# A hybrid encoder layer on eight cores: each 1 MB weight unit stored as two blocks of 512 KB

## The chip, the cores and the metric

The kernel runs on the eight cores of one Trainium2 chip at once. Its time is that of the slowest core, in device microseconds (us). The time before is the median of three runs. A core has TensorE (PE; its weight loads are PEld), VectorE (DVE), ScalarE (ACT), GpSimd (POOL) and SyncE (SP), and sixteen DMA engines that bring data from the memory outside (HBM) into its SBUF of 128 partitions. The program on each core is the same; cores differ in their rows of `x` and their half of the output columns.

## The reference

One layer of an encoder with 256 rows and a width of 2,048, all in float32:

```python
h = _rmsnorm(x, norm_w[layer])
u = jnp.einsum('bsd,dn->bsn', h, w_in[layer])
aq, ak, av, az, rq, rk, rv, rz, ga, gr = _split_cols(u)
o_a = _window_attention(aq, ak, av, q_norm_w[layer], k_norm_w[layer], sinks[layer])
o_r = _retention(rq, rk, rv, ret_gn_w[layer])
y_a = jnp.einsum('bsn,nd->bsd', (o_a * jax.nn.silu(az)).astype(x.dtype), w_br_attn[layer])
y_r = jnp.einsum('bsn,nd->bsd', (o_r * jax.nn.silu(rz)).astype(x.dtype), w_br_ret[layer])
merged = jax.nn.sigmoid(ga) * y_a + jax.nn.sigmoid(gr) * y_r
x = x + jnp.einsum('bsd,de->bse', merged, w_out[layer]).astype(x.dtype)
```

Most of its bytes are weights: the combined input projection, two branch projections of 2,048 x 2,048 and the output projection.

## The kernel before

Each core computes 64 rows and half of the output columns, so all eight read nearly all weights. The weights come as a stream of 156 units of 1 MB. A unit is an array of 128 partitions by 2,048 floats (`UNIT_ELEMS`), so 8 KB for each partition, and lies in HBM as one run: partition 0's 8 KB, then partition 1's, and so on. The host lays it out so (`weight_stream`, `out_stream`). 148 units are in `stream`; they are "wide" (two tiles of the contraction for two column blocks) or "deep" (four tiles for one block). The last eight hold the output projection (`w_out`).

In SBUF the units go around a ring of eight slots, `w_raw` (`RING = 8`). SyncE issues one DMA for each unit in `load_unit`, in the order of the list `UNITS`, which is also the order in which TensorE uses them. Ahead of a unit SyncE waits for two things: that the slot's last unit was used (`wide_done`, or `deep_lo` for a deep unit), and that the unit three places back has landed:

```python
if u >= IN_FLIGHT:
    landed = u - IN_FLIGHT
    sp.wait_ge(raw_loaded[landed % RING], 16 * (landed // RING + 1))
```

So at most three units are under way (`IN_FLIGHT = 3`). The very last unit comes as four DMAs of 256 KB, with 2 KB for each partition, so that its products can begin on the first part (line 318). Between the units stand a few smaller loads: `x` (4 KB and 8 KB for each partition), `tab`, `vec`, and later `decay_s` and `res` (2 KB for each partition).

TensorE multiplies wide units straight out of `w_raw` (`wide_products`, line 823, and line 818 for the value columns of retention; `out_products`, line 842). Deep units are first split into two parts by ScalarE and VectorE (lines 359 and 488) and then multiplied three times (lines 775 to 777). The attention and the retention run between the units, on the other engines and in short stretches of TensorE. At the end VectorE adds the residual and SyncE stores the output in two DMAs of 128 KB, with 1 KB for each partition.

Of the kernel before, what the change touches and what calls it, by code (L numbers as in the profile page):

```python
# [20 lines left out]
P = 128  # L21
# [44 lines left out]
OUT_PARTS, OUT_KT, OUT_NB = 2, 4, NB // 2  # L66
# [5 lines left out]
UNITS = [("deep", n) for n in range(DEEP_UNITS)] + [("wide", n) for n in range(_FIRST_WIDE)]  # L72
# [4 lines left out]
OUT_UNITS = STEPS  # L77
RING = 8
IN_FLIGHT = 3
W_SLOTS = 2  # L80
UNIT_ELEMS = DEEP_KT * NB


T_IDENT, T_DIST, T_SLOPE, T_ZETA = 0, P, 2 * P, 2 * P + LH
# [38 lines left out]
def hybrid_block_kernel(nc, x, x_own, stream, w_out, vectors, tables, decay, out):  # L123
# [40 lines left out]
    with ExitStack() as ctx:  # L164
# [8 lines left out]
        def sb(name, shape, offset, dt=F32):  # L173
            size = 4
            for n in shape[1:]:
                size *= n
            return nc.alloc_sbuf_tensor_at(name, shape, dt, offset=offset), offset + (size + 31) // 32 * 32
# [5 lines left out]

        w_raw, _ = sb("w_raw", [P, RING, UNIT_ELEMS], r_ring)
        w_hi, o = sb("w_hi", [P, W_SLOTS, WIDE_KT, NB], r_split, F32R)
# [75 lines left out]
        def sem(name):  # L261
            return ctx.enter_context(nc.semaphore(name))


        raw_loaded = [sem(f"raw_loaded{s}") for s in range(RING)]
# [4 lines left out]
        last_loaded, decay_loaded = [sem(f"last_loaded{k}") for k in range(OUT_KT)], sem("decay_loaded")  # L270
# [27 lines left out]
        @block.sync  # L298
        def _(sp):
            def load_unit(u):  # L300

                if u >= RING:
                    kind, n = UNITS[u - RING]
                    if kind == "wide":
                        sp.wait_ge(wide_done, n + 1)
                    else:
                        sp.wait_ge(deep_lo, 2 * (n + 1))
                if u >= IN_FLIGHT:
                    landed = u - IN_FLIGHT
                    sp.wait_ge(raw_loaded[landed % RING], 16 * (landed // RING + 1))  # L310
                src = stream[u] if u < len(UNITS) - OUT_UNITS else w_out[u - (len(UNITS) - OUT_UNITS)]
                if u < LAST:
                    sp.dma_start(w_raw[:, u % RING, :], src).then_inc(raw_loaded[u % RING], 16)
                    return

                for k in range(OUT_KT):
                    part = slice(k * UNIT_ELEMS // OUT_KT, (k + 1) * UNIT_ELEMS // OUT_KT)
                    sp.dma_start(w_raw[:, u % RING, part], src[:, part]).then_inc(last_loaded[k], 16)


            halves = [slice(n * HALF, (n + 1) * HALF) for n in range(2)]
            sp.dma_start(x_s[:, 1, halves[0]], x[P:SEQ, halves[0]]).then_inc(x_loaded[0], 16)
            sp.dma_start(tab[:, :], tables).then_inc(tab_loaded, 16)
            sp.dma_start(vec[:, :], vectors).then_inc(vec_loaded, 16)
            sp.dma_start(x_s[:, 1, halves[1]], x[P:SEQ, halves[1]]).then_inc(x_loaded[1], 16)  # L325
            for u in range(DEEP_UNITS):
                load_unit(u)
            sp.dma_start(x_s[:, 0, :], x[0:P, :]).then_inc(x_loaded[2], 16)
            for u in range(DEEP_UNITS, len(UNITS)):
                load_unit(u)  # L330
                if u == Q_T_AT:
                    sp.dma_start(decay_s[OWN, :], decay).then_inc(decay_loaded, 16)
                if u == GR_T_AT[0]:
                    sp.dma_start(res[:, :], x_own).then_inc(res_loaded, 16)

            for part in range(OUT_PARTS):
                cols = slice(part * OUT_NB, (part + 1) * OUT_NB)
                sp.wait_ge(out_ready, part + 1)
                sp.dma_start(out[:, cols], out_s[:, cols]).then_inc(out_stored, 16)
            sp.wait_ge(out_stored, 16 * OUT_PARTS)  # L340
# [641 lines left out]
def weight_stream(w_in, w_bra, w_brr):  # L982

    import numpy as np

    def wide_pair(w, first, second):

        pair = np.stack([w[:, first:first + NB], w[:, second:second + NB]], axis=1)
        return pair.reshape(WIDE_KT, STEPS, P, 2, NB).transpose(1, 2, 0, 3, 4).reshape(STEPS, P, UNIT_ELEMS)

    def halves(w, col):
        return [wide_pair(w, col + p * NB, col + HALF + p * NB) for p in range(2)]

    wide = halves(w_in, COL_AQ) + [wide_pair(w_in, COL_RQ, COL_RQ + NB)]
    for col in (COL_AZ, COL_GA, COL_GR, COL_RZ):
        wide += halves(w_in, col)
    wide += halves(w_bra, 0) + halves(w_in, COL_RV) + halves(w_brr, 0)
    deep = []
    for col in [COL_KV] + [COL_RK + b * NB for b in range(2)]:
        w = w_in[:, col:col + NB].reshape(DEEP_UNITS, DEEP_KT, P, NB)  # L1000
        deep.append(w.transpose(0, 2, 1, 3).reshape(DEEP_UNITS, P, UNIT_ELEMS))
    by_kind = {"wide": np.concatenate(wide), "deep": np.concatenate(deep)}
    return np.stack([by_kind[kind][n] for kind, n in UNITS[:-OUT_UNITS]])


def out_stream(w_out, half):

    w = w_out[:, half * HALF:(half + 1) * HALF].reshape(2, OUT_STEPS, 2, P, 2, OUT_PARTS, OUT_NB)
    return w.transpose(5, 1, 3, 0, 2, 4, 6).reshape(OUT_UNITS, P, UNIT_ELEMS)


def build_program(bacc):
    nc = bacc.Bacc("TRN2", target_bir_lowering=False, num_devices=CORES)

    def given(name, shape):
        return nc.dram_tensor(name, shape, F32, kind="ExternalInput").ap()

    x, x_own = given("x", (SEQ, D)), given("x_own", (P, NB))
    stream = given("stream", (len(UNITS) - OUT_UNITS, P, UNIT_ELEMS))
    w_out = given("w_out", (OUT_UNITS, P, UNIT_ELEMS))  # L1020
    vectors, tables, decay = given("vectors", (P, V_COLS)), given("tables", (P, T_COLS)), given("decay", (CHUNK, RET_COLS))
    out = nc.dram_tensor("out", (P, NB), F32, kind="ExternalOutput").ap()
    hybrid_block_kernel(nc, x, x_own, stream, w_out, vectors, tables, decay, out)
    return nc
# [38 lines left out]
```

## Time and profile before

| What | us |
|---|---|
| Median of three runs | 504.91 (503.27 to 505.34) |
| Profiled execution, its own time | 504.97 |
| Span of its slowest core (7) | 503.2 |
| Spans of the eight cores | 498.5 to 503.2 |
| TensorE busy | 396.5 |
| Packets of the sync queue's DMAs | 98.1% of 16 engines' span |

A profile shows one execution on one core. A "packet" in it is what one DMA engine moves in one go: for a weight unit one partition's 8 KB, so 128 packets a unit, eight on each engine. Every DMA also leaves sixteen tiny packets, one for each engine, which report its end. The "share of 16 engines" is the time that packets took, whether data flowed or was waited for, divided by sixteen times the span; so a share times the length of a stretch times sixteen, divided by a number of packets, is the mean time of one packet. A packet is counted in the stretch in which it starts, so the share of a short stretch can be a little above 100%.

### The profile page before, as it was taken

To read this page: it belongs to the slowest core of one execution; us is meant where nothing else is said; L and a number is where in the kernel's file an instruction comes from. 1 tells how busy PE (TensorE), PEld (TensorE's weight loads), DVE (VectorE), ACT (ScalarE), POOL (GpSimd) and SP (SyncE) were. 2 spreads that over 40 slices of the span, in tenths; PEclk is the share of its full clock that TensorE was granted. 3 is DMA by queue.
4 is the path that set the end of the run, shared out by engine and by line. 5 is a ranking of instruction groups with operands and counts; after the bars stand their busy time and mean duration, and the time that the engine had idled before them with its cause. 6 is when DMAs were issued, how large, how long until landed. Compare 5 with 4: busy or idle time off the path is not lost.

```text
span 503.2 us, 4617 instructions; the slowest of 8 cores (498.5 to 503.2 us)
## 1 busy us (share of the span) xinstructions
PE 396.5 (79%) x1944; PEld 183.4 (36%) x1944; DVE 96.3 (19%) x175; ACT 72.0 (14%) x116; POOL 1.4 (0%) x6
## 2 busy tenths in 40 slices
PE   2489869799968969696949999988986766667576
PEld 2353243454415343342316543333323333212143
DVE  1644512452012110101004301010110020210100
ACT  1641210362011210101013201010010000000000
POOL 0000000000000000000000000000000000000000
PEclk9989979999998979799998999999999999998998
DMA  8999999999999999999999999999999999999995
GB/s 196 329 347 341 345 345 328 330 341 336 344 340 351 329 335 348 333 334 350 346 337 338 335 326 335 339 341 335 343 333 334 339 345 324 356 343 343 320 346 203
DMA packets 24212, 166.80 MB, mean 331 GB/s; under 512 B 2880, under 2 KB 3264, under 8 KB 4224
## 3 DMA queue, kind: packets, MB, share of 16 engines
q1 hardware_dynamic: 24128, 166.52, 98.1%
q8 instruction: 15, 0.25, 0.2%
q14 instruction: 5, 0.04, 0.0%
q0 software_dynamic: 64, 0.00, 0.0%
HBM read 166.24 MB, written 0.26 MB: 331 GB/s over the span
## 4 chain that ended last, share of the span: by engine, by line
DMA 91%; PE 5%; DVE 2%; ACT 1%; issue 1%; SPq 0%; DVEq 0%
DMA w_raw<-stream 87%; DMA w_raw<-w_out 4%; PE wide_acc L842 1%; PE wide_acc L823 1%; DVE w_lo L488 1%; PE deep_acc L775 1%; ACT w_hi L359 1%; PE deep_acc L777 1%; PE deep_acc L776 1%; ACT squares L371 0%; DVE hT_own L497 0%; SPq L310 0%; DVE hT_lo L505 0%; PE mis L745 0%; SPq L325 0%
## 5 line engine op out<-in xcount | busy, mean ns | idle before, releaser
L823 PE MATMUL wide_acc<-w_raw,hT_own 128*64 128x512 f32 x704 | 162.2, 599 | 15.1 <-DMA w_raw<-stream 15.1
L823 PEld LDWEIGHTS wide_acc<-w_raw,hT_own 128*64 128x64 f32 x704 | 46.1, 136 | 110.6 <-issue 81.1
L775 PE MATMUL deep_acc<-w_hi,hT_hi 128*128 128x512 f32 x80 | 39.0, 487 | 31.9 <-DVE w_lo L488 31.9
L488 DVE TENSOR_TENSOR w_lo<-w_raw,w_hi 128x1024 fp32r<-128x1024 f32 x24 | 28.5, 1222 | 128.3 <-ACT w_hi L359 128.1
L818 PE MATMUL wide_acc<-w_raw,uT 128*64 128x256 f32 x256 | 32.7, 399 | 17.0 <-DMA w_raw<-stream 17.0
L823 PE MATMUL wide_acc<-w_raw,grT 128*64 128x512 f32 x128 | 32.2, 632 | 16.0 <-DMA w_raw<-stream 16.0
L777 PE MATMUL deep_acc<-w_hi,hT_lo 128*128 128x512 f32 x80 | 36.7, 459 | 0.0
L776 PE MATMUL deep_acc<-w_lo,hT_hi 128*128 128x512 f32 x80 | 36.6, 458 | 0.0
L823 PE MATMUL wide_acc<-w_raw,gaT 128*64 128x512 f32 x128 | 31.0, 605 | 6.4 <-DMA w_raw<-stream 6.4
L775 PEld LDWEIGHTS deep_acc<-w_hi,hT_hi 128*128 128x128 f32 x80 | 18.8, 236 | 44.6 <-DVE w_lo L488 20.8
L359 ACT ACTIVATE w_hi<-w_raw 128x1024 fp32r<-128x1024 f32 x24 | 24.2, 1048 | 70.5 <-DMA w_raw<-stream 65.1
L818 PEld LDWEIGHTS wide_acc<-w_raw,uT 128*64 128x64 f32 x256 | 17.9, 141 | 32.0 <-DMA w_raw<-stream 20.8
L823 PEld LDWEIGHTS wide_acc<-w_raw,grT 128*64 128x64 f32 x128 | 8.5, 141 | 38.0 <-DMA w_raw<-stream 22.4
L842 PE MATMUL wide_acc<-w_raw,mT 128*64 128x256 f32 x128 | 16.8, 414 | 6.6 <-DMA w_raw<-w_out 6.0
L776 PEld LDWEIGHTS deep_acc<-w_lo,hT_hi 128*128 128x128 f32 x80 | 18.8, 236 | 3.9
L777 PEld LDWEIGHTS deep_acc<-w_hi,hT_lo 128*128 128x128 f32 x80 | 18.3, 228 | 4.7
L680 DVE TENSOR_SCALAR uT<-deep_acc,vec 128x512 f32<-128x512 f32 x8 | 6.0, 751 | 69.3 <-PE deep_acc L937 69.3
L823 PEld LDWEIGHTS wide_acc<-w_raw,gaT 128*64 128x64 f32 x128 | 7.8, 136 | 25.6 <-DMA w_raw<-stream 15.0
L842 PEld LDWEIGHTS wide_acc<-w_raw,mT 128*64 128x64 f32 x128 | 10.2, 147 | 13.5 <-issue 7.2
L935 PE MATMUL deep_acc<-aT_hi,x_hi 128*128 128x512 f32 x32 | 14.3, 448 | 0.0
L468 ACT ACTIVATE uT<-deep_acc,vec 128x512 f32<-128x512 f32 x8 | 5.5, 687 | 61.1 <-PE deep_acc L937 61.1
L745 PE MATMUL mis<-tab,x_s 128*128 128x128 f32 x32 | 6.6, 357 | 8.9 <-DMA tab<-tables 5.6
(123 smaller groups left out, 196.0 us busy)
## 6 DMA issues: line engine op xcount, KB each, us to landing
w_raw<-stream SPq DMA_DIRECT2D x148, 1024.0 KB, 9.2
w_raw<-w_out SPq DMA_DIRECT2D x7, 1024.0 KB, 9.3
x_s<-x SPq DMA_DIRECT2D x2, 512.0 KB, 6.4
x_s<-x SPq DMA_DIRECT2D x1, 1024.0 KB, 12.1
w_raw<-w_out SPq DMA_DIRECT2D x4, 256.0 KB, 7.4
res<-x_own SPq DMA_DIRECT2D x1, 256.0 KB, 9.1
out<-out_s SPq DMA_DIRECT2D x2, 128.0 KB, 4.4
tab<-tables SPq DMA_DIRECT2D x1, 146.0 KB, 4.4
```

The costliest lines, as they stand in the source:

```text
L359: nc.scalar.activation(w_hi[:, s % W_SLOTS].rearrange("p k n -> p (k n)"), w_raw[:, u % RING, e * WIDE_KT * NB:(e + 1) * WIDE_KT * NB], AC ...
L468: nc.scalar.activation(uT[:, c, :], deep_acc[0][:, :], ACT.Copy, scale=vec[:, V_NORM + c:V_NORM + c + 1]).then_inc(uT_ready[0], 1)
L488: nc.vector.tensor_tensor(w_lo[:, s % W_SLOTS].rearrange("p k n -> p (k n)"), w_raw[:, u % RING, e * WIDE_KT * NB:(e + 1) * WIDE_KT * NB], ...
L680: nc.vector.tensor_scalar(uT[:, c, :], deep_acc[1][:, :], vec[:, V_NORM + c:V_NORM + c + 1], None, ALU.mult).then_inc(uT_ready[1], 1)
L745: return nc.tensor.transpose(dst, src, ident)
L775: nc.tensor.matmul(dst, hT_hi[:, kt, toks], hi, start=(kt == 0), stop=False)
L776: nc.tensor.matmul(dst, hT_hi[:, kt, toks], lo, start=False, stop=False)
L777: ins = nc.tensor.matmul(dst, hT_lo[:, kt, toks], hi, start=False, stop=(kt == KT - 1))
L818: ins = nc.tensor.matmul(acc[a * CHUNK:(a + 1) * CHUNK, cols], uT[:, kt, h * CHUNK:(h + 1) * CHUNK], w[:, k, a, cols], start=(first and i ...
L823: ins = nc.tensor.matmul(acc[a * CHUNK:(a + 1) * CHUNK, :], own_cols(pair, kt), w[:, k, a, :], start=first, stop=last)
L842: ins = nc.tensor.matmul(wide_acc[(W_OUT + part) % 2][a * CHUNK:(a + 1) * CHUNK, 0:OUT_NB], own_cols(W_OUT, kt), w[:, k, a, :], start=(kt ...
L935: nc.tensor.matmul(dst, x_hi[:, t, cols], aT_hi[:, t, :], start=(t == 0), stop=False)
```

## The change

A unit lies in memory as two blocks of 512 KB: block 0 holds the first 4 KB of every partition's row, block 1 the second 4 KB. The host writes it so (`in_pieces`). The DMA of a unit reads, for each partition, 4 KB from either block, and writes them side by side in the same 8 KB of `w_raw`; so SBUF holds what it held. The four DMAs of the last unit take their quarters out of the block that holds them. Nothing else changes.

```diff
+PIECES = 2
+PIECE = UNIT_ELEMS // PIECES
...
                 if u < LAST:
-                    sp.dma_start(w_raw[:, u % RING, :], src).then_inc(raw_loaded[u % RING], 16)
+                    sp.dma_start(w_raw[:, u % RING, :].rearrange("p (b n) -> p b n", b=PIECES),
+                                 src.rearrange("b p n -> p b n")).then_inc(raw_loaded[u % RING], 16)
                     return
...
                 for k in range(OUT_KT):
-                    part = slice(k * UNIT_ELEMS // OUT_KT, (k + 1) * UNIT_ELEMS // OUT_KT)
-                    sp.dma_start(w_raw[:, u % RING, part], src[:, part]).then_inc(last_loaded[k], 16)
+                    first = k * UNIT_ELEMS // OUT_KT
+                    part = slice(first % PIECE, first % PIECE + UNIT_ELEMS // OUT_KT)
+                    sp.dma_start(w_raw[:, u % RING, first:first + UNIT_ELEMS // OUT_KT],
+                                 src[first // PIECE, :, part]).then_inc(last_loaded[k], 16)
...
+def in_pieces(units):
+
+    import numpy as np
+
+    return np.ascontiguousarray(units.reshape(-1, P, PIECES, PIECE).transpose(0, 2, 1, 3))
...
-    stream = given("stream", (len(UNITS) - OUT_UNITS, P, UNIT_ELEMS))
-    w_out = given("w_out", (OUT_UNITS, P, UNIT_ELEMS))
+    stream = given("stream", (len(UNITS) - OUT_UNITS, PIECES, P, PIECE))
+    w_out = given("w_out", (OUT_UNITS, PIECES, P, PIECE))
```

No instruction moves on any engine. On SyncE, at the end of the program, the last units of the stream and the output projection stand so before (each row is one DMA or several alike, with its shape in floats and the semaphores waited for ahead of it):

```order
L313 DMA w_raw<-stream 128x2048 [waits raw_loaded7,wide_done]
L313 DMA w_raw<-stream 128x2048 [waits raw_loaded0,wide_done]
L313 DMA w_raw<-w_out 128x2048 [waits raw_loaded1,wide_done]
L313 DMA w_raw<-w_out 128x2048 [waits raw_loaded2,wide_done]
L318 DMA w_raw<-w_out 128x512 [waits raw_loaded0,wide_done]
L318 DMA w_raw<-w_out 128x512 x3
```

and so after, on the same engine at the same place:

```order
L315 DMA w_raw<-stream 128x2x1024 [waits raw_loaded7,wide_done]
L315 DMA w_raw<-stream 128x2x1024 [waits raw_loaded0,wide_done]
L315 DMA w_raw<-w_out 128x2x1024 [waits raw_loaded1,wide_done]
L315 DMA w_raw<-w_out 128x2x1024 [waits raw_loaded2,wide_done]
L322 DMA w_raw<-w_out 128x512 [waits raw_loaded0,wide_done]
L322 DMA w_raw<-w_out 128x512 x3
```

The order, the counts and the waits are the same; the shape of a unit's DMA goes from 128x2048 to 128x2x1024.

## Rows read from the trace of the kernel before

**Rows 1.** The page's head and first part: busy time of engines, share, instructions.

```profile
span 503.2 us, 4617 instructions; the slowest of 8 cores (498.5 to 503.2 us)
...
PE 396.5 (79%) x1944; PEld 183.4 (36%) x1944; DVE 96.3 (19%) x175; ACT 72.0 (14%) x116; POOL 1.4 (0%) x6
```

**Rows 2.** The page's slices: DMA busy tenths and GB/s, 40 slices of the span.

```profile
DMA  8999999999999999999999999999999999999995
GB/s 196 329 347 341 345 345 328 330 341 336 344 340 351 329 335 348 333 334 350 346 337 338 335 326 335 339 341 335 343 333 334 339 345 324 356 343 343 320 346 203
```

**Rows 3.** The page's DMA queues: packets, MB, share of sixteen engines' span.

```profile
DMA packets 24212, 166.80 MB, mean 331 GB/s; under 512 B 2880, under 2 KB 3264, under 8 KB 4224
...
q1 hardware_dynamic: 24128, 166.52, 98.1%
...
HBM read 166.24 MB, written 0.26 MB: 331 GB/s over the span
```

**Rows 4.** The chain that ended last: share of the span by engine, by line.

```profile
DMA 91%; PE 5%; DVE 2%; ACT 1%; issue 1%; SPq 0%; DVEq 0%
DMA w_raw<-stream 87%; DMA w_raw<-w_out 4%; PE wide_acc L842 1%; PE wide_acc L823 1%; DVE w_lo L488 1%; PE deep_acc L775 1%; ACT w_hi L359 1%; PE deep_acc L777 1%; PE deep_acc L776 1%; ACT squares L371 0%; DVE hT_own L497 0%; SPq L310 0%; DVE hT_lo L505 0%; PE mis L745 0%; SPq L325 0%
```

**Rows 5.** SyncE's waits: us in total, times, longest us.

```profile
SPq L310 <- DMA w_raw<-stream: 388.0, 143, 4.0
...
SPq L313 <- PE wide_acc L823: 2.2, 8, 0.4
```

**Rows 6.** DMA issues: count, KB each, median us from issue to landing.

```profile
w_raw<-stream SPq DMA_DIRECT2D x148, 1024.0 KB, 9.2
w_raw<-w_out SPq DMA_DIRECT2D x7, 1024.0 KB, 9.3
...
w_raw<-w_out SPq DMA_DIRECT2D x4, 256.0 KB, 7.4
```

**Rows 7.** DMA packets and queue, 90 to 470 us, columns as in rows 3.

```profile
DMA packets 17762, 128.65 MB, mean 339 GB/s; under 512 B 1975, under 2 KB 1975, under 8 KB 2103
...
q1 hardware_dynamic: 17746, 128.42, 99.6%
```

**Rows 8.** The same, 501.8 to 502.5 us (the second store).

```profile
DMA packets 144, 0.13 MB, mean 187 GB/s; under 512 B 16, under 2 KB 144, under 8 KB 144
...
q1 hardware_dynamic: 144, 0.13, 54.4%
```

**Rows 9.** The same, 496.8 to 498.4 us (last unit and first store).

```profile
DMA packets 261, 0.33 MB, mean 209 GB/s; under 512 B 35, under 2 KB 160, under 8 KB 261
...
q1 hardware_dynamic: 261, 0.33, 56.9%
```

**Rows 10.** The same, 404 to 414 us (the load of res).

```profile
DMA packets 587, 3.48 MB, mean 348 GB/s; under 512 B 66, under 2 KB 66, under 8 KB 194
...
q1 hardware_dynamic: 586, 3.47, 101.5%
q14 instruction: 1, 0.01, 0.4%
```

**Rows 11.** The same, 78 to 90 us (the load of decay).

```profile
DMA packets 593, 3.88 MB, mean 324 GB/s; under 512 B 71, under 2 KB 71, under 8 KB 135
...
q1 hardware_dynamic: 593, 3.88, 99.0%
```

**Rows 12.** The same, 1.7 to 6.7 us (x, tables and vectors).

```profile
DMA packets 501, 0.98 MB, mean 196 GB/s; under 512 B 176, under 2 KB 304, under 8 KB 501
...
q1 hardware_dynamic: 501, 0.98, 88.9%
```

**Rows 13.** Busy us (and instructions) by engine, clock, DMA share, GB/s, 20 to 470 us.

```profile
core 7: us, PE busy (x) PEld busy (x) DVE busy (x) ACT busy (x) POOL busy (x), PEclk, DMA share, GB/s
20.00:470.00 450.00, 367.66 (x1772) 165.72 (x1771) 87.01 (x160) 65.55 (x108) 1.16 (x2) 0.95 1.00 339
```

**Rows 14.** The last steps of the chain: start us, us, step.

```profile
493.40 7.11 PE wide_acc L842 x48
...
500.61 0.42 DVE out_s L739
```

More of the change, by code:

```diff
@@ L1002, in weight_stream @@
     by_kind = {"wide": np.concatenate(wide), "deep": np.concatenate(deep)}
-    return np.stack([by_kind[kind][n] for kind, n in UNITS[:-OUT_UNITS]])
+    return in_pieces(np.stack([by_kind[kind][n] for kind, n in UNITS[:-OUT_UNITS]]))
+def in_pieces(units):
+    import numpy as np
+    return np.ascontiguousarray(units.reshape(-1, P, PIECES, PIECE).transpose(0, 2, 1, 3))
 def out_stream(w_out, half):
     w = w_out[:, half * HALF:(half + 1) * HALF].reshape(2, OUT_STEPS, 2, P, 2, OUT_PARTS, OUT_NB)
-    return w.transpose(5, 1, 3, 0, 2, 4, 6).reshape(OUT_UNITS, P, UNIT_ELEMS)
+    return in_pieces(w.transpose(5, 1, 3, 0, 2, 4, 6).reshape(OUT_UNITS, P, UNIT_ELEMS))
 def build_program(bacc):
```

## The prediction

> **What bounds the kernel now.** I read the page from the top down: first the engines' shares, then the slices, the DMA queues, the chain, and last single stretches of the stream. The reader should see first that no compute engine is full: TensorE, the busiest, works 396.5 of 503.2 us [rows 1], and between 20 and 470 us 367.66 of 450 at a granted clock of 0.95, near the upper level of 2.4 GHz [rows 13]. The DMA engines are full: nine tenths or more in every slice but the first and the last, and they move 320 to 356 GB/s there [rows 2], and the sync queue's traffic alone fills 98.1% of sixteen engines' span [rows 3]. The chain that ended last says the same: 91% of it is DMA, 87% the weight stream [rows 4]. SyncE waits 388.0 us for the landing of the unit three back, and only 2.2 us for TensorE to free a slot [rows 5]. So the ring is never short of room, and the time of the kernel is the time in which the engines carry 166.52 MB. At the 339 GB/s of the long stretch [rows 7] that is 491 us; the rest is the start and a tail in which the last products and the store run [rows 14]. The run that was profiled took 504.97 us for a span of 503.2, and the median of the three runs is 504.91, so a sum made on one holds for the other.
>
> **What a packet costs.** The change alters one thing about this stream, so I need the price of a packet by its size. The store at the end is 128 packets of 1 KB with 16 tiny completion packets: 54.4% of 0.7 us on 16 engines is 6.09 us, 47.6 ns for each 1 KB packet [rows 8]. Just before it 101 packets of 2 KB, 125 of 1 KB and 35 tiny ones take 56.9% of 1.6 us on 16 engines, 14.57 us; less the 125 at 47.6 ns that leaves 85.3 ns for a 2 KB packet [rows 9]. So 1 KB more costs 37.7 ns, and a packet has a fixed part of 2 x 47.6 - 85.3 = 9.9 ns (9.3 if each tiny packet is charged 10 ns). I take 10 ns. On the same line an undisturbed packet of 4 KB would take 161 ns and one of 8 KB 311 ns (estimates).
>
> In the stream itself an 8 KB packet takes longer. In the stretch from 90 to 470 us the queue is busy 99.6% of 380 us on 16 engines, 6,056 us; its 1,975 tiny packets and 128 of 2 KB take about 31 us, and the other 15,643 share 6,025 us: 385 ns each [rows 7]. So 74 ns of each, 19%, is no work of the engine itself but waiting for data.
>
> **The change, part by part.**
>
> *Weight units.* 148 units of the stream and 7 of the output projection [rows 6] change from 128 packets of 8 KB to 256 of 4 KB. One of sixteen engines carries 155 x 8 = 1,240 packets of 8 KB now, and 2,480 of 4 KB after. The bytes, the number of DMA instructions, the waits ahead of them and the completion counts stay. The price is 1,240 more packets per engine:
> - at the undisturbed fixed part, 10 ns each: 12.4 us, if all of it adds to the time;
> - nothing, if the wait for data shrinks by as much: the engines could carry 16 x 4,096 B / 161 ns = 407 GB/s at the new size and 421 at the old, and both stand above the 339 that they get;
> - by the nearest stretches with small packets inside the stream. From 404 to 414 us 128 packets of 2 KB run among 392 of 8 KB. 101.5% of 10 us on 16 engines is 162.4 us; less 392 x 385 ns and 66 tiny ones at 10 ns, 10.8 us are left, 84 ns for each small one [rows 10]; four of them would be 49 ns shorter than one of 8 KB: -16 ns for each of three extra packets, -20 us over 1,240. From 78 to 90 us 64 of 2 KB run among 458 of 8 KB, and the same working leaves 204 ns for each [rows 11]: +144 ns for each extra, +178 us. Packets of 4 KB themselves stand only in the first microseconds, where 88.9% of 5 us on 16 engines, less 128 packets of 1,168 bytes at 53 ns and 176 smaller ones at 15, leaves 61.7 us for 197 of them, 313 ns each [rows 12]; two of those against 385 would be +241 ns, 299 us in all. All requests begin there, and a stretch of 12 us puts every slowness on 64 packets, so I use these two ends only to say that the price need not be small.
>
> The two stretches inside the stream lie on either side of the undisturbed price, and their rates (348 and 324 GB/s) on either side of 339. I take the 10 ns, and let half of it be absorbed by a shorter wait for data: +6.2 us. Half is my choice between all and nothing; no row settles it.
>
> The fixed part can be weighed against a rule. The Trainium skill, page "DMA: Bandwidth & Descriptors", section "Why small descriptors are slow (HBM only)", gives each packet about 3 bus cycles on top of its 32-byte beats. By the rows a beat is 37.7 / 32 = 1.18 ns, so the page's price is 3.5 ns (an estimate) where the rows show 10; by the page alone the whole cost would be 1,240 x 3.5 = 4.4 us, in place of 12.4.
>
> *The place of the halves in memory.* A unit was read as one run of 1 MB; now each engine goes to and fro between two blocks 512 KB apart, one packet here, one there. No row of before shows that pattern, so I put nothing on it in the sum; it is what the last two rivals are about.
>
> *The last unit.* Its four DMAs keep 128 packets of 2 KB each [rows 6]; only the distance between them in memory halves, from 8 to 4 KB. Nothing for it. The words in SBUF are the same, so products, splits and evictions are untouched; the tail from 493.40 us [rows 14] stays as it is.
>
> The sum: 505 + 6 = **511 us**. What comes later because of it: each unit lands about 0.04 us later than its forerunner did, and TensorE, which already waits for most units, waits that much more. Nothing hides behind the stream that could grow into its place.
>
> **The rivals.**
>
> 1. *The memory is the limit, and packets are free.* For it: undisturbed engines are faster than 339 GB/s at either size (407 and 421, above), and the stream with 2 KB packets among it keeps 348 GB/s [rows 10]. Against it: at 4 KB the margin is thinner, and the waits of 74 ns need not shrink one for one. Time: 504 to 507, near 505.
> 2. *Shorter packets lose less waiting for data: faster.* An engine that alternates between two places, in smaller pieces, may meet the others less often at the same place. For it: the 2 KB packets at 84 ns [rows 10], which wait not at all, and the slices of 350, 351 and 356 GB/s [rows 2], which show that the memory can give more. It decides if the 74 ns fall by over 10 per 8 KB. At 351 GB/s throughout, 166.52 MB take 474 us in place of 491: -17 us, 488. The change of sign comes where the wait per 8 KB falls below 64 ns. Beside it stands the Trainium skill, page "DMA: Bandwidth & Descriptors", section "iDMA fabric — 4 AXI ports for 8 engines, asymmetric across TPBs", whose table has two cores of one memory streaming DMAs of 1 MiB with rows of 4 KiB at about 702 GB/s together, 351 each.
> 3. *Going to and fro costs more than the packets.* Each jump of 512 KB may find the memory less ready than the next 8 KB of a run. For it: the stretch with 2 KB packets at 324 GB/s [rows 11]. Against it: the stretch at 348 [rows 10]. At 324 throughout, the stream takes 491 x 339 / 324 = 514 us: +23, 528. The Trainium skill, the same page, section "Latency and other measured facts", tells of copies whose rows lie 512 KiB apart at 207 GB/s where 214 were had at best, 3% less.
> 4. *The packets do not become 4 KB* because the destination is still one run of 8 KB. The instruction's own shape is 128x2x1024 after, so I give it little, and it falls together with rival 1 in time.
>
> **How the numbers follow.** I give my forecast (507.5 to 518) 0.33, the far slower case (518 to 535) 0.10, rivals 1 and 4 together 0.26, and the faster case (485 to 502) 0.31. A measurement here tells about 0.5%, 2.5 us, from no change; so faster 0.31, same 0.26, slower 0.43. The likeliest case by itself runs from 507 to 518. Since cases of both signs hold much of the chance, the range reaches from 490 to 522: it leaves out the part of the faster case that would be at 351 GB/s throughout or better (about 0.10) and most of the far slower one (about 0.08).
>
> **What the changed kernel's profile would show.** The queue's count of packets rises by 155 x 128 = 19,840, from 24,128 to 43,968, with "under 8 KB" rising by 39,680; if it does not, rival 4 holds. Between 90 and 470 us the rate should be about 335 GB/s and a 4 KB packet should take about 195 ns (385 + 5, halved); 192 and 339 mean rival 1, under 187 rival 2, over 200 rival 3. The landing of a unit should go from 9.2 to about 9.3 us. SyncE should still wait for landings and not for TensorE, and the DMA share should stay at 0.99 or more; a lower share, with engines idle between units, would mean that making twice the descriptors has become the limit, which I have not priced. The forecast is wrong if the wait for data moves with the layout by more than the 10 ns that it prices, in either direction.

## The result, and the profile after

The changed kernel took 513.89 us (513.01 to 515.23, four runs), the kernel before 504.71 us beside it: a ratio of 1.0187, with a 95% interval from 1.017 to 1.0205, so 9.2 us slower. The forecast was 511, slower by 6. A ratio, here and below, is worked out from the runs in the faster of the two states that executions fall into, while a median counts all runs, so a ratio need not be the quotient of two medians.

The page of the changed kernel, its head, engines, slices, queues and chain, to be laid beside [rows 1] to [rows 4]:

```profile
span 511.7 us, 4617 instructions; the slowest of 8 cores (507.8 to 511.7 us)
...
PE 416.6 (81%) x1944; PEld 191.8 (37%) x1944; DVE 96.4 (19%) x175; ACT 72.0 (14%) x116; POOL 1.4 (0%) x6
...
GB/s 204 330 341 331 320 339 332 334 325 339 336 327 333 337 338 327 327 337 331 328 332 338 339 324 333 339 328 327 336 347 319 319 343 333 327 321 341 329 327 223
DMA packets 44052, 166.80 MB, mean 326 GB/s; under 512 B 2880, under 2 KB 3264, under 8 KB 43904
...
q1 hardware_dynamic: 43968, 166.52, 98.7%
...
DMA 62%; PE 35%; DVE 1%; ACT 1%; SPq 0%; issue 0%; DVEq 0%
DMA w_raw<-stream 57%; PE wide_acc L828 20%; DMA w_raw<-w_out 5%; PE deep_acc L940 2%; PE deep_acc L780 2%; PE deep_acc L782 2%; PE deep_acc L781 2%; PE deep_acc L941 2%; PE deep_acc L942 2%; PE mis L750 1%; PE mis L926 1%; DVE w_lo L493 1%; PE wide_acc L847 1%; ACT w_hi L364 1%; PE mis L887 0%
```

TensorE is busy 20 us longer, since its granted clock was lower in this execution (0.89 from 20 to 470 us, [rows 13] has 0.95). The packets are what was said: 19,840 more on the sync queue, and 39,680 more under 8 KB. Of the 40 slices of the rate, 25 are lower, most of them by a little. The long stretch, from 90 to 470 us (columns as in rows 7):

```profile
DMA packets 32730, 126.05 MB, mean 332 GB/s; under 512 B 1933, under 2 KB 1933, under 8 KB 32714
...
q1 hardware_dynamic: 32714, 125.82, 99.9%
```

332 GB/s in place of 339, at a share of 99.9% in place of 99.6. The price of a packet is worked out as for [rows 7]: 99.9% of 380 us on 16 engines is 6,074 us; less 1,933 tiny packets at 10 ns and 128 of 2 KB at 85 ns, 30,653 packets of 4 KB share 6,044 us, 197.2 ns each. Two make 394.3 ns, where one of 8 KB took 385.2: **9.1 ns for each extra packet**.

On core 7 that accounts for the whole difference. Before, 98.1% of 503.2 us is 493.6 us of packets on each engine; after, 98.7% of 511.7 is 505.0: 11.4 us more, and 1,240 x 9.1 ns is 11.3. The engines' idle time went from 9.6 to 6.7 us, which gives 2.9 back, and 11.4 - 2.9 is the 8.5 us by which the span grew. Core 7 is the steepest, though. By the same working the mean of all eight cores has 491.6 us of packets before and 501.4 after, so 9.8 us more or **7.9 ns for each extra packet**; the idle time goes from 8.9 to 8.6 us and the span from 500.5 to 510.0.

The trace also keeps the time of every single packet, and that settles what a packet costs where nothing waits. On core 7, from 90 to 470 us, two thirds of the 8 KB packets before took 309 ns to the nanosecond, and four fifths of the 4 KB packets after took 159. Twice 159 less 309 is a fixed 9 ns. All the waiting, up to the means of 385 and 197, is in the other packets.

SyncE's waits (us in total, times, longest) and the landing of a unit (count, KB, median us), beside [rows 5] and [rows 6]:

```profile
SPq L312 <- DMA w_raw<-stream: 390.3, 143, 3.7
...
SPq L315 <- PE wide_acc L828: 2.0, 6, 0.4
```

```profile
w_raw<-stream SPq DMA_DIRECT2D x148, 1024.0 KB, 9.5
w_raw<-w_out SPq DMA_DIRECT2D x7, 1024.0 KB, 9.4
```

It waits for landings, hardly for TensorE. One thing looks like another cause: the chain is now 35% PE where it was 5%. From 320 to 420 us (busy us and instructions of each engine, granted clock, DMA share, GB/s) the granted clock was 0.81, between the two levels, and TensorE had work for 93 of 100 us:

```profile
320.00:420.00 100.00, 93.48 (x424) 40.54 (x418) 10.13 (x23) 5.61 (x8) 0.00 (x0) 0.81 1.00 331
```

While TensorE runs without a gap, a chain that is followed back runs along it. But the DMA share there is 1.00 and SyncE hardly waited for a slot, so the transfers still set the pace. The lower clock did not make the loss either. In the same execution a core of each die took about the same time at quite different clocks:

```profile
core 1: 507.8 us, clock 0.864
...
core 4: 508.7 us, clock 0.973
```

And on the chip of the next two experiments the kernel before ran at a mean clock of 0.89 in its 17 runs, and took 503.07 us.

### The profile page after: what moved, and what is told of

Read it like the earlier page. It is cut to its first block, busy times and chain, and to the rows that moved or that the text cites. A ratio compares the mean times of both kernels' runs of the same rounds, so it can differ in the third digit from the quotient of the medians.

```text
span 511.7 us, 4617 instructions; the slowest of 8 cores (507.8 to 511.7 us)
## 1 busy us (share of the span) xinstructions
PE 416.6 (81%) x1944; PEld 191.8 (37%) x1944; DVE 96.4 (19%) x175; ACT 72.0 (14%) x116; POOL 1.4 (0%) x6
## 3 DMA queue, kind: packets, MB, share of 16 engines
q1 hardware_dynamic: 43968, 166.52, 98.7%
## 4 chain that ended last, share of the span: by engine, by line
DMA 62%; PE 35%; DVE 1%; ACT 1%; SPq 0%; issue 0%; DVEq 0%
DMA w_raw<-stream 57%; PE wide_acc L828 20%; DMA w_raw<-w_out 5%; PE deep_acc L940 2%; PE deep_acc L780 2%; PE deep_acc L782 2%; PE deep_acc L781 2%; PE deep_acc L941 2%; PE deep_acc L942 2%; PE mis L750 1%; PE mis L926 1%; DVE w_lo L493 1%; PE wide_acc L847 1%; ACT w_hi L364 1%; PE mis L887 0%
## 5 line engine op out<-in xcount | busy, mean ns | idle before, releaser
L828 PE MATMUL wide_acc<-w_raw,hT_own 128*64 128x512 f32 x704 | 169.6, 621 | 17.2 <-DMA w_raw<-stream 17.2
L828 PEld LDWEIGHTS wide_acc<-w_raw,hT_own 128*64 128x64 f32 x704 | 47.3, 140 | 117.4 <-issue 84.4
L823 PE MATMUL wide_acc<-w_raw,uT 128*64 128x256 f32 x256 | 36.5, 441 | 9.7 <-DMA w_raw<-stream 9.6
L828 PE MATMUL wide_acc<-w_raw,gaT 128*64 128x512 f32 x128 | 35.4, 705 | 0.0
L823 PEld LDWEIGHTS wide_acc<-w_raw,uT 128*64 128x64 f32 x256 | 19.9, 155 | 26.4 <-DMA w_raw<-stream 14.1
L847 PE MATMUL wide_acc<-w_raw,mT 128*64 128x256 f32 x128 | 15.4, 384 | 7.9 <-DMA w_raw<-w_out 7.2
L828 PEld LDWEIGHTS wide_acc<-w_raw,gaT 128*64 128x64 f32 x128 | 9.6, 155 | 20.5 <-issue 20.5
L940 PE MATMUL deep_acc<-aT_hi,x_hi 128*128 128x512 f32 x32 | 15.8, 492 | 0.0
L941 PE MATMUL deep_acc<-aT_lo,x_hi 128*128 128x512 f32 x32 | 13.9, 434 | 0.0
## 6 DMA issues: line engine op xcount, KB each, us to landing
x_s<-x SPq DMA_DIRECT2D x1, 1024.0 KB, 11.9
```

The costliest lines, as they stand in the source:

```text
L823: ins = nc.tensor.matmul(acc[a * CHUNK:(a + 1) * CHUNK, cols], uT[:, kt, h * CHUNK:(h + 1) * CHUNK], w[:, k, a, cols], start=(first and i ...
L828: ins = nc.tensor.matmul(acc[a * CHUNK:(a + 1) * CHUNK, :], own_cols(pair, kt), w[:, k, a, :], start=first, stop=last)
L847: ins = nc.tensor.matmul(wide_acc[(W_OUT + part) % 2][a * CHUNK:(a + 1) * CHUNK, 0:OUT_NB], own_cols(W_OUT, kt), w[:, k, a, :], start=(kt ...
L940: nc.tensor.matmul(dst, x_hi[:, t, cols], aT_hi[:, t, :], start=(t == 0), stop=False)
L941: nc.tensor.matmul(dst, x_hi[:, t, cols], aT_lo[:, t, :], start=False, stop=False)
```

## The experiments

The theory after the result, **A**: a packet has a fixed price, its wait for data goes with its bytes, and nothing absorbs the price. Its rivals: **B**, that the way to and fro between two blocks costs and not the packets; and **the forecast's own step**, that half of the price is absorbed.

**Packets of 4 KB out of memory as it was.** The halves of a partition's 8 KB go to two places in SBUF, so the packets are cut at the destination and the source stays one run.

```diff
-        w_raw, _ = sb("w_raw", [P, RING, UNIT_ELEMS], r_ring)
+        w_raw, _ = sb("w_raw", [P, PIECES, RING, PIECE], r_ring)
...
-                    sp.dma_start(w_raw[:, u % RING, :], src).then_inc(raw_loaded[u % RING], 16)
+                    sp.dma_start(w_raw[:, :, u % RING, :], src.rearrange("p (b n) -> p b n", b=PIECES)).then_inc(raw_loaded[u % RING], 16)
```

> Packets of 4 KB as in the changed kernel, but the memory as before: one run of 1 MB a unit, and the two halves of a partition's 8 KB go to two places in SBUF. Theory A (each packet has a fixed price of 9 to 10 ns, and the wait for data per byte does not shrink): as slow as the changed kernel, 512 to 516 us, a 4 KB packet at 195 to 198 ns from 90 to 470 us. Theory B (the to and fro between two blocks 512 KB apart costs, not the packets): 504 to 506 us, a 4 KB packet at 192 to 193 ns.

Measured: 513.01 us beside 503.07, a ratio of 1.0206 (1.0186 to 1.0226). Core 7 from 90 to 470 us:

```profile
DMA packets 32799, 126.33 MB, mean 332 GB/s; under 512 B 1935, under 2 KB 1935, under 8 KB 32783
...
q1 hardware_dynamic: 32783, 126.10, 100.1%
```

30,720 packets of 4 KB at 197.1 ns, by the same working. Theory B falls: with the memory as before, packets of 4 KB make the whole loss, and the two blocks make none that can be seen. (Here the halves go to two places in SBUF, so the packets jump at the other end. That such a jump costs just what one between the blocks does is not excluded by this run alone; but the packets that wait for nothing take 159 ns here too.)

**Packets of 2 KB**, the changed kernel with four blocks.

```diff
-PIECES = 2
+PIECES = 4
```

> Four blocks of 256 KB a unit, packets of 2 KB: three extra packets for each 8 KB, 3,720 an engine. Theory A: 3,720 x 9.1 ns = +34 us, 535 to 542 us, a 2 KB packet at 101 to 104 ns (83.5 undisturbed and 18 to 19 of waiting). Half absorbed, as was forecast for 4 KB: +17, 522. Theory B with a price for each jump: twice the jumps of the changed kernel, +18, 523.

Measured: 538.48 us, a ratio of 1.0697 (1.0678 to 1.0715), +35 us. Cores 7 and 0, the same stretch:

```profile
DMA packets 60593, 120.50 MB, mean 317 GB/s; under 512 B 1846, under 2 KB 1846, under 8 KB 60578
...
q1 hardware_dynamic: 60578, 120.29, 100.0%
```

```profile
DMA packets 60626, 120.56 MB, mean 317 GB/s; under 512 B 1852, under 2 KB 1852, under 8 KB 60611
...
q1 hardware_dynamic: 60611, 120.35, 98.4%
```

On core 7, 58,732 packets (nearly all of 2 KB) take 103.2 ns each; four are 412.8, or 9.2 ns for each of the three extra ones. On core 0 they take 101.5 ns, but the share is 98.4%: there a part of the price stands as idle time between packets, which theory A did not foresee. What makes those gaps was not tried. The time is that of theory A, three times the extra packets and more than three times the loss; half absorbed would have been 522, and a price for each jump 523.

**One unit under way at a time**, to see whether the wait inside a packet is due to the demand.

```diff
-IN_FLIGHT = 3
+IN_FLIGHT = 1
```

> The kernel before with one unit under way at a time in place of three, so that the DMA engines stand idle between units and each core asks less of the memory. The time goes far up (each unit some 5 us, 700 to 900 us in all); what counts is the mean 8 KB packet inside. Theory M (the 74 ns of waiting in a packet come from a memory that is asked for more than it has, and so should shrink when less is asked): under 350 ns. Theory L (the wait goes with the bytes and not with the demand): 375 to 390 ns.

One run: 815.09 us. Core 7, from 100 to 800 us:

```profile
DMA packets 20183, 144.71 MB, mean 207 GB/s; under 512 B 2244, under 2 KB 2244, under 8 KB 2629
...
q1 hardware_dynamic: 20165, 144.45, 59.2%
```

59.2% of 700 us on 16 engines, less the small packets, is 6,575 us for 17,536 packets of 8 KB: 375.0 ns. Less the 311 ns of an undisturbed one, 64 are left of the 74 ns, though the core moved 207 GB/s in place of 339. By the same working the eight cores have 365 to 378 ns, 373 in the mean (core 1, the slowest, 370). That lies just below the lower bound of theory L and far from M: most of the wait stays. The test is a weak one, however. While the queue was busy it still moved about 350 GB/s (144.45 MB in 59.2% of 700 us), so only the pauses between the bursts were longer. It stays open how far cores that burst at the same moment disturb one another; a core alone was not tried.

**Packets of 16 KB.** Two units lie side by side for each partition and come in one DMA of 2 MB; the control has the same DMAs with the memory as before, so packets of 8 KB that alternate between two units 1 MB apart.

```diff
...
+                if u in PAIRED:
+                    sp.dma_start(w_raw[:, u % RING:u % RING + 2, :].rearrange("p b n -> p (b n)"),
+                                 stream[u // 2].rearrange("p b n -> p (b n)")).then_inc(raw_loaded[u % RING], 16)
+                    return
...
```

The rest of the edit, which is not shown, lets SyncE wait for both slots of a pair, lets the engines that use a unit wait for its pair, and orders the memory. 144 units come in pairs.

> Two units side by side in memory and in SBUF, one DMA of 2 MB, packets of 16 KB for 144 units: 576 packets fewer for an engine. Theory A: 576 x 9.1 ns = -5 us, 499 to 501 us, a 16 KB packet at about 760 ns. Theory B: no jumps less inside a run, 504 to 506. In either theory landings in steps of 2 MB may cost some us at the start and at the end.

> DMAs of 2 MB as in the kernel with 16 KB packets, but the memory as before, so 8 KB packets that go to and fro between two units 1 MB apart. Theory A: packets as before, 504 to 506 us, 385 ns for 8 KB. Theory B: each packet is a jump, as in the changed kernel: 509 to 514 us, 390 to 395 ns.

Measured: 506.36 us, a ratio of 1.0058 (1.0037 to 1.008), and for the control 509.09, 1.013 (1.0097 to 1.0163). Both missed theory A's times; the control's lies in theory B's range. But what was lost is not in the packets: from 200 to 440 us, by the records of single packets, the mean of the eight cores is 762 ns for 16 KB and 385 for 8 KB, as theory A has them and not B. In the control SyncE waits for TensorE to free a slot, and TensorE is nearly full at a clock of 0.80 (SyncE's waits, then busy time by engine, on its slowest core, 2):

```profile
SPq L321 <- DMA w_raw<-stream: 278.7, 48, 9.2
SPq L321 <- PE wide_acc L838: 139.2, 24, 8.0
```

```profile
120.00:220.00 100.00, 97.20 (x423) 45.41 (x424) 15.45 (x19) 14.62 (x18) 0.00 (x0) 0.80 0.99 339
...
320.00:420.00 100.00, 95.11 (x449) 43.65 (x449) 10.83 (x24) 5.61 (x8) 0.00 (x0) 0.81 1.00 340
```

A pair needs two free slots of eight at once, which leaves TensorE less room to fall behind, and I took that for the cause. The rows do not bear it out: the DMA share is 0.99 and 1.00 and the rate 339 and 340 GB/s, while in the kernel before, core 7 had this:

```profile
120.00:220.00 100.00, 82.55 (x363) 40.01 (x360) 15.26 (x18) 14.13 (x17) 0.00 (x0) 0.91 1.00 341
320.00:420.00 100.00, 78.23 (x426) 34.10 (x422) 10.07 (x23) 5.08 (x8) 0.00 (x0) 0.98 1.00 338
```

The control's slices of the rate show other places, 315 in the twelfth, 278 in the thirty-eighth, where the pairs end, and 144 at the very end:

```profile
GB/s 213 340 341 344 341 344 332 338 333 335 343 315 337 346 343 347 343 347 333 332 343 346 341 348 339 344 334 336 337 346 342 346 337 344 339 329 344 278 320 144
```

How much of the loss each of them makes was not worked out. I then made pairs only for units 4 to 35 and 100 to 143:

```diff
-PAIRED = range(DEEP_UNITS, len(UNITS) - OUT_UNITS)
+PAIRED = [*range(4, 36), *range(100, 144)]
```

> Packets of 16 KB in DMAs of 2 MB only for the 76 units from 4 to 35 and from 100 to 143, where TensorE had some slack in most traces; single units of 8 KB packets elsewhere. 304 packets fewer for an engine: theory A gives 304 x 9.1 ns = -2.8 us, 0.9945 of before, if no slot of the ring is missed. Theory R (what a DMA of 2 MB costs in ring space eats it): 1.000 to 1.005.

> The same DMAs of 2 MB for the same units, with the memory as before, so 8 KB packets. Theory A: no packet fewer, 1.000 of before where the ring space costs nothing; Theory R: 1.002 to 1.008. Between this and the kernel with 16 KB packets theory A expects 0.5 to 0.6%.

Measured, beside 510.52 us of the kernel before on that chip: 518.10, a ratio of 1.0104 (1.0058 to 1.015), and 517.34, 1.0135 (1.0106 to 1.0165). No better than all pairs, and outside either theory's range. The slices of the first of them show one cause:

```profile
GB/s 191 339 344 332 339 342 317 354 332 313 284 343 333 345 339 329 338 331 333 329 337 336 339 343 333 337 340 344 330 337 318 331 306 317 311 318 258 311 351 211
```

284 in the eleventh slice and 258 in the thirty-seventh stand at the changes from pairs to single units: the second single unit waits for the last pair, and until it lands only 1 MB is under way. In the first pair of kernels that change stands in the thirty-eighth slice. In the last two kernels that wait is one DMA earlier, and pairs are made for all but units 36 to 51, the first four and the output projection:

```diff
...
+                    back = u - IN_FLIGHT
-                    slot, count = landed_of(u - IN_FLIGHT)
+                    slot, count = landed_of(back - 1 if back in PAIRED and LEAD[back] == back else back)
...
```

> 16 KB packets in DMAs of 2 MB for 128 units (all but 36 to 51, where the rate had dipped, the first four and the output projection), and at each change from pairs to single units SyncE no longer waits for a landing that leaves only 1 MB under way. 512 packets fewer for an engine. Theory A (9.1 ns a packet, and the loss of the earlier pairs was the change from pairs to singles): -4.7 us, 0.990 to 0.994 of before. Theory R (DMAs of 2 MB cost ring space wherever they stand): 1.000 to 1.010.

> The same with 8 KB packets. Theory A: 0.998 to 1.002, and the kernel with 16 KB packets 0.9% below it. Theory R: 1.005 to 1.015.

Measured, beside 504.15: 503.18 us with 16 KB packets, a ratio of 0.9973 (0.9955 to 0.9991), and 503.71, 0.999 (0.9974 to 1.0007), with 8 KB. So the pairs themselves now cost nothing that can be measured. With the fatter packets the kernel is 0.3% faster than before, its interval just clear of no change, where theory A expected 0.6 to 1.0; against the control the intervals overlap. Core 7 from 200 to 440 us, at 16 KB and at 8 KB:

```profile
DMA packets 5767, 82.14 MB, mean 342 GB/s; under 512 B 641, under 2 KB 641, under 8 KB 769
...
q1 hardware_dynamic: 5759, 82.02, 99.8%
```

```profile
DMA packets 10631, 81.17 MB, mean 338 GB/s; under 512 B 634, under 2 KB 634, under 8 KB 762
...
q1 hardware_dynamic: 10623, 81.05, 99.4%
```

4,990 packets of 16 KB at 764.5 ns against 9,861 of 8 KB at 385.3, or 770.7 for two: 6.2 ns less, where 9.1 were expected (by the records of single packets the mean of the eight cores is 765 ns against 2 x 384.9, 5 ns less). The eight spans of the profiled run with 16 KB packets show the rest (core, span, mean granted clock):

```profile
core 0: 501.0 us, clock 0.963
core 1: 496.4 us, clock 0.952
core 2: 495.2 us, clock 0.948
core 3: 499.2 us, clock 0.949
core 4: 496.3 us, clock 0.959
core 5: 498.5 us, clock 0.949
core 6: 497.5 us, clock 0.952
core 7: 494.8 us, clock 0.959
```

Their mean is 497.4 us, against 500.2 for the kernel with 8 KB packets (498.5 to 501.5): the mean core gains 2.8 us, 512 packets by 6.2 ns make 3.2. But the time is that of the slowest core, and the cores now lie 6.2 us apart in place of 3.0. Over all the runs that the ratios count it is the same: the mean core takes 497.7 us with 16 KB packets and 500.6 with 8 KB, and the cores lie 6.3 and 3.6 us apart. Why they scatter more is open.

## Why the prediction was right, and where its size was off

*The bound.* The transfers set the time before and after; TensorE's 93% of a stretch did not change that. As forecast.

*The price of a packet.* 10 ns from the two smallest kinds of packets at the end of the program [rows 8, 9]; 9 ns between the packets of the stream that wait for nothing, and with the waiting 9.1 at 4 KB and 9.2 at 2 KB on core 7 (7.9 at 4 KB on the mean core). Right, and far from either end that the stretches with a few small packets gave, -16 and +144 ns [rows 10, 11]. Ten or twelve microseconds with 64 or 128 small packets, whose time is what is left of a large sum, say nothing about one packet. The 3 cycles for each packet of the Trainium skill (page "DMA: Bandwidth & Descriptors", section "Why small descriptors are slow (HBM only)"), 3.5 ns as estimated ahead, were too few here: they would be 4.4 us, and the two traces show 9.8 on the mean core and 11.4 on core 7.

*Half of it absorbed.* This step missed, and it is the term that was mis-sized: 6.2 us was forecast, 9.2 measured. Half was a choice that no row settled, as the forecast says itself; nothing absorbed would have been 505 + 12.4 = 517, and the time lies halfway between the two. The number held because the whole price is small, not because of this step. I had supposed that a packet which takes longer would wait less for its data. With the undisturbed times of the forecast (85, 161, 311 and 613 ns for 2, 4, 8 and 16 KB), the wait for 8 KB of data is 72 ns in packets of 2 KB, 73 in 4 KB, 74 in 8 KB and 76 in 16 KB. It goes with the bytes. (The forecast's undisturbed times were drawn out from packets of 1 and 2 KB; the records of single packets have 84, 159, 309 and 611 ns, and with these the wait is 76 to 77 ns in all four.) So nearly all of a packet's price adds to the time: on core 7 in full but for the 2.9 us that the engines stood less idle, and on the mean core 7.9 of 9 ns. Why the wait follows the bytes, the runs do not show. The rate of 335 GB/s, the 195 ns and the landing of 9.3 us of the forecast came out as 332, 197.2 and 9.5 for the same reason.

*The two blocks.* Nothing was put on them, and they cost nothing that can be seen: 1.0206 without them, 1.0187 with them, in intervals that overlap; nor did packets of 8 KB that alternate between places 1 MB apart take longer (385.3 ns, against 385.2 [rows 7]). The loss of 3% that the Trainium skill tells of at 512 KiB (the same page, section "Latency and other measured facts"), in copies of another form, is not seen here.

*The rivals.* That packets are free because the memory is the limit is refuted: at 407 GB/s undisturbed against 339 there seemed to be room, but the waits stand in series with the packets and not beside them. Shorter packets do not wait less for the same bytes. The Trainium skill's two cores with rows of 4 KiB, about 702 GB/s together (the same page, section "iDMA fabric — 4 AXI ports for 8 engines, asymmetric across TPBs"), would be 351 each and 488 us here (an estimate); the trace has 332 GB/s. The slower case of the two blocks did not come, and the packets did become 4 KB.

*The tail.* I said that it stays. The chain's last stretch of products began 11.9 us later, with 32 products in place of 48, and was 3.4 us shorter (against [rows 14]), so its end moved by the 8.5 us of the span:

```profile
505.31 3.70 PE wide_acc L847 x32
509.11 0.42 DVE out_s L744
```

## What to carry to other kernels

Where DMA engines are busy all the time, as here, count packets, not only bytes: in these runs the time of an engine was the packets' fixed price plus the bytes' time plus the bytes' wait, and the three added up. Take the fixed price from two sizes of packets in a place where nothing waits, and do not assume that a wait elsewhere will make room for it. Look at more than the slowest core when you work out such a price. Fatter packets paid here only when enough bytes stayed under way where the sizes of DMAs change; whether the slots of the ring mattered as well is not shown.

## What the runs showed of the hardware

With eight cores streaming, packets of 2, 4, 8 and 16 KB took 103.2, 197.2, 385.2 and 764.5 ns on core 7: close to a line of 9 ns and 47 ns for each KB. The packets that wait for nothing took 84, 159, 309 and 611 ns there, a fixed 9 ns and 37.5 to 37.6 for each KB; about 90, 80, 66 and 43% of the packets were such, so the share that waits grows with the size. So 9 to 10 of the 47 ns are waiting. The wait fell little (74 to 64 ns for 8 KB) when the core moved 207 GB/s in place of 339 in bursts of about 350. And the granted clock of TensorE stayed near 0.8 for whole stretches of 100 us in some executions, as in the control's above, where the same stretches of the kernel before had 0.91 and 0.98 on core 7; what decides between them the runs do not show.
